# A layer's first four units on operands without the norm's inverse, and squares summed by full products with ones

### What does this kernel compute?

```python
def rms_norm(x, g):
    xf = x.astype(jnp.float32)
    y = xf * lax.rsqrt(jnp.mean(xf * xf, axis=-1, keepdims=True) + EPS)
    return (y * g.astype(jnp.float32)).astype(x.dtype)

# first block, its feed-forward and its last residual
v_ = rmsnorm(h, g_pre_mlp[i])
a = jax.nn.relu(jnp.einsum('bsd,df->bsf', v_, w_up[i]))
ff = jnp.einsum('bsf,fd->bsd', a * a, w_down[i])
h = h + rmsnorm(ff, g_post_mlp[i])
...
h = h + rmsnorm(gate * ple, g_post_ple[i])

# second block, for each of two layers
h = rms_norm(x, norm1_g[l])
u = h @ w_in[l]                      # first columns: values and gates of the convolution
y_a = conv_module(u_conv, ...)       # a * sigmoid(gt), causal convolution of 31 taps, layer norm
y_b = mla(...)
y_c = hgrn2(...)
gates = jax.nn.sigmoid(u_gate)
mix = gates[:, :, 0] * y_a + gates[:, :, 1] * y_b + gates[:, :, 2] * y_c
x = x + mix @ w_out[l]
h2 = rms_norm(x, norm2_g[l])
x = x + jnp.square(jax.nn.relu(h2 @ w_ff1[l])) @ w_ff2[l]
```

### Which lines change?

- The last residual pass before a layer (for layer 0 the one of the first block, for layer 1 the second product of layer 0's feed-forward) now also makes raw operands: ScalarE writes the leading part of the residual times the gain (`N1h`), VectorE the rest (`N1l`), without the inverse.
- The first four units of a layer (two gates, two values of the convolution) multiply these raw operands. VectorE and ScalarE put the inverse in afterwards: the gate is multiplied by it ahead of the sigmoid, the sigmoid by it again ahead of the value.
- The operands with the inverse (`HID`, `Uh`, `Ul2`), which all later units use, are made between these scalings.
- In layer 0, and in the feed-forward of the first block, the squares are summed by full products: a 128 x 128 matrix of ones times each tile of squares, step by step inside the first unit, into two banks (one for the first block). VectorE then multiplies the result by the identity and reduces it to the form the root reads (`diagonal_sums`). Layer 1 keeps the small products, now behind the first raw unit.
- The spread of the inverse stands in the middle of the second unit.

The declarations of `N1h`, `N1l` and two semaphores are left out.

```diff
@@ -751,16 +758,19 @@
                 if f >= 2:
                     pe.wait_ge(oT_ready[f % 2], n.next(oT_ready[f % 2]))
                 transposed(f % 2, [otok[:, b, f * P:(f + 1) * P] for b in range(QB)])
+            def unit_and_sums(acts, tok, squares):
+
+                for k in split_steps(split_chunk(), acts, tok, ready=u_ready):
+                    pe.wait_ge(tile_square, n.next(tile_square))
+                    for h in range(tok.parts):
+                        mm = pe.matmul(ps[:, 5 + 2 * h, 0:tok.width], ones[:, :], tok.part(squares[:, k, :], h),
+                                       start=(k == 0), stop=(k == KD - 1))
+                mm.then_inc(tile_sums, 1)
+
             def feed_forward(acts, tok, per, by_tile=False):
 
                 if by_tile:
-                    for k in split_steps(split_chunk(), acts, tok, ready=u_ready):
-                        pe.wait_ge(tile_square, n.next(tile_square))
-                        for i in range(tok.tiles):
-                            c = tok.start + i * tok.rows
-                            mm = pe.matmul(ps[0:tok.rows, 6, i:i + 1], HID[:, k, c:c + tok.rows], ones[:, 0:1],
-                                           start=(k == i == 0), stop=(k == KD - 1 and i == tok.tiles - 1))
-                    mm.then_inc(sums_done, 1)
+                    unit_and_sums(acts, tok, HID)
                 else:
                     split_project(acts, tok, 1, ready=u_ready)
                     sums(HID[:, 0, :], tok)
...
@@ -833,10 +843,16 @@
             pe.wait_ge(consts2_in, 16 * 5)
             for layer in range(LAYERS):
                 kept = kept_tokens(layer)
-                sums(M[:, 0, :], T2, M[:, KD - 1, :])
-                spread(T2)
+                N1k = [(N1h[:, k, :], N1l[:, k, :]) for k in range(KD)]
+                if layer == 0:
+                    unit_and_sums(N1k, T2, M)
+                else:
+                    split_project(N1k, T2, 1, ready=u_ready)
+                    sums(M[:, 0, :], T2, M[:, KD - 1, :])
+                split_unit(split_chunk(), N1k, T2, halfway=lambda: spread(T2))
+                split_project(N1k, T2, 2)
                 split_project(U2k, T2, 1, ready=u_ready)
-                split_project(U2k, T2, 8 - 1)
+                split_project(U2k, T2, 8 - 5)
                 split_project(U2k, kept, 8)
                 split_project(U2k, T2, 2 + 4)
                 pe.wait_ge(conv_ready, n.next(conv_ready))
...
@@ -1136,6 +1152,12 @@
             def square(dst, src, tok, k, ready, by=1, done=sq_ready):
                 act.wait_ge(ready, n.next(ready, by))
                 act.activation(tok.of(dst[:, k, :]), tok.of(src[:, k, :]), ACT.Square).then_inc(done, 1)
+
+            def raw_lead_and_square(layer, k, done):
+
+                act.wait_ge(h_ready, n.next(h_ready))
+                act.activation(N1h[:, k, :], H[:, k, :], ACT.Copy, scale=norm1_gain(layer, k)).then_inc(raw_lead, 1)
+                act.activation(M[:, k, :], H[:, k, :], ACT.Square).then_inc(done, 1)
 
             def summed_square(dst, src, tok, k, ready):
                 square(dst, src, tok, k, ready, done=last_square if k == KD - 1 else sq_ready)
...
@@ -1376,8 +1398,9 @@
             act.preload_act_table(ACT.Sqrt)
             root(T1)
             split_weights()
+            act.wait_ge(consts2_in, 16 * 5)
             for k in range(KD):
-                summed_square(M, H, T2, k, h_ready)
+                raw_lead_and_square(0, k, tile_square)
 
 
             for layer in range(LAYERS):
...
@@ -1386,10 +1409,26 @@
                     act.dma_start(mlaw[pair % 2], w_mla[bass.ds(layer * 4 + pair, 1)].rearrange("o p c -> p (o c)")).then_inc(mlaw_in[pair % 2], 16)
 
                 load_pair(0)
+
+                def scaled_sigmoid(t):
+                    act.wait_ge(x_ready, n.next(x_ready))
+                    act.activation(relu[:, t, :], relu[:, t, :], ACT.Sigmoid)
+                    act.drain().then_inc(sig_ready, 1)
+
+                b, done = take()
+                act.wait_ge(unit_done[b], done)
                 root(T2)
-                if layer > 0:
-                    split_weights()
-                split_inputs(HID, T2, whole_ready)
+                act.preload_act_table(ACT.Sigmoid)
+                split_weights()
+                scaled_sigmoid(0)
+                used_up()
+                for k in range(4):
+                    split_input(HID, T2, whole_ready, k)
+                used_up()
+                scaled_sigmoid(1)
+                for k in range(4, KD):
+                    split_input(HID, T2, whole_ready, k)
+                used_up()
                 act.wait_ge(lb_max_ready, n.next(lb_max_ready))
                 act.activation(lb_e, lb_e, ACT.Exp).then_inc(lb_exp_ready, 1)
                 act.preload_act_table(ACT.Sigmoid)
@@ -1407,7 +1446,7 @@
                 def queries(h):
                     evacuate(qg[h % 2], T2, ready=q_ready, split=True)
 
-                for c in range(CONV_TILES):
+                for c in range(2, CONV_TILES):
                     evacuate(relu[:, c % 2, :], T2, func=ACT.Sigmoid, ready=sig_ready, split=True)
                     used_up()
                 for m in range(KD):
...
@@ -1648,7 +1687,9 @@
                     used_up()
                     lead_and_square(Uh, v2[:, V2["norm2"] + k:V2["norm2"] + k + 1], kept, k)
                 root(kept)
-                feed_forward(kept, FF2_PER, (lambda k: summed_square(M, H, T2, k, h_ready)) if layer < LAYERS - 1 else None)
+                feed_forward(kept, FF2_PER, (lambda k: raw_lead_and_square(layer + 1, k, last_square if k == KD - 1 else sq_ready)) if layer < LAYERS - 1 else None)
+                if layer < LAYERS - 1:
+                    split_weights()
             for k in range(KD):
                 act.wait_ge(h_ready, n.next(h_ready))
                 act.dma_start(out[:, k, :], H[:, k, META:]).then_inc(out_done, 16)
...
@@ -1706,6 +1747,23 @@
                 dve.scalar_tensor_tensor(tok.of(rest[:, k, :]), tok.of(H[:, k, :]), gain, tok.of(lead[:, k, :].bitcast(F32)),
                                          ALU.mult, ALU.subtract).then_inc(u_ready, 1)
 
+            def rest_of_raw(layer, k):
+
+                dve.wait_ge(raw_lead, n.next(raw_lead))
+                dve.scalar_tensor_tensor(N1l[:, k, :], H[:, k, :], norm1_gain(layer, k), N1h[:, k, :].bitcast(F32),
+                                         ALU.mult, ALU.subtract).then_inc(u_ready, 1)
+
+            def sum_but_last(src, tok, k):
+
+                if k < KD - 1:
+                    add_square(src, tok, k)
+                if k == KD - 2:
+                    dve.drain().then_inc(sum_ready, 1)
+
+            def raw_and_square(layer, k):
+                rest_of_raw(layer, k)
+                sum_but_last(M, T2, k)
+
             def rest_and_square(lead, rest, gain, tok, k):
 
                 rest_of_product(lead, rest, gain, tok, k)
...
@@ -1726,6 +1784,18 @@
                 invert(tok)
                 dve.wait_ge(spread_done, n.next(spread_done))
                 return ps[:, 4:4 + tok.parts, 0:tok.width]
+
+            def diagonal_sums(tok):
+
+                dve.wait_ge(tile_sums, n.next(tile_sums))
+                each = tok.tiles // tok.parts
+                views = [ps[0:tok.rows, 5 + 2 * h, 0:tok.width].rearrange("p (i c) -> p i c", c=tok.rows) for h in range(tok.parts)]
+                for v in views:
+                    dve.tensor_tensor(v, v, ident[0:tok.rows, 0:tok.rows].unsqueeze(1).to_broadcast([tok.rows, each, tok.rows]), ALU.mult)
+                dve.drain()
+                for h, v in enumerate(views):
+                    dve.tensor_reduce(ps[0:tok.rows, 6, h * each:(h + 1) * each], v, AX, ALU.add)
+                dve.drain().then_inc(sums_done, 1)
 
             def feed_forward_root(tok):
 
...
@@ -1765,10 +1835,8 @@
                         dve.tensor_tensor(tok.of(dst[:, m, :]), tok.of(dst[:, m, :]), psum_of(b, tok), ALU.add).then_inc(unit_free[b], 1)
                         if last:
                             dve.drain().then_inc(done_tile, 1)
-                        if last and summed is not None and m < KD - 1:
-                            add_square(*summed, m)
-                        if last and summed is not None and m == KD - 2:
-                            dve.drain().then_inc(sum_ready, 1)
+                        if last and summed is not None:
+                            summed(m)
 
                 with n.loop(FF_GROUPS - 1, per):
                     group(False)
...
@@ -1966,9 +2034,10 @@
                 if k > 0:
                     rest_of_product(Uh, Ul1, col("g_pre_mlp", k - 1), T1, k - 1)
             rest_of_product(Uh, Ul1, col("g_pre_mlp", KD - 1), T1, KD - 1)
+            diagonal_sums(T1)
             feed_forward_root(T1)
             dve.wait_ge(m_zero, 1)
-            feed_forward(M, T1, FF_PER, m_ready, (U, T1))
```

(52 more changed lines are left out.)

### What does the profiler show before the change?

How to read it: one execution, slowest core, us unless ns; L and a number is a source line. 1 busy time by engine, 2 the same in 40 slices (tenths; PEclk the granted TensorE clock), 3 DMA queues, 4 the chain that set the end, 5 groups by cost and what they waited for, 6 DMA issues and landing times.

```text
span 2836.2 us, 43791 instructions
## 1 busy us (share of the span) xinstructions
PE 2710.9 (96%) x16720; PEld 2384.3 (84%) x16720; DVE 1360.0 (48%) x2045; ACT 971.8 (34%) x1546; POOL 916.1 (32%) x396
## 2 busy tenths in 40 slices
PE   7998999999789998999999999999998999999998
PEld 5787888887589998888999999999986777788887
DVE  5665433324469685443352232577774443533322
ACT  4445333323422333342332332323234342333322
POOL 2211344444224221111444444343221113444444
PEclk9998899999889999998999999999999999999999
DMA  4120132222212111101222222222111112222223
GB/s 148 63 83 28 62 109 97 96 92 93 67 58 94 57 53 55 38 30 38 90 83 95 91 89 89 87 90 82 53 53 49 36 37 68 89 97 93 93 96 111
DMA packets 61792, 215.07 MB, mean 76 GB/s; under 512 B 8144, under 2 KB 8144, under 8 KB 61648
## 3 DMA queue, kind: packets, MB, share of 16 engines
q1 hardware_dynamic: 56192, 198.80, 21.2%
q10 hardware_dynamic: 5024, 12.82, 1.4%
q0 software_dynamic: 432, 1.43, 0.2%
HBM read 210.85 MB, written 2.16 MB: 75 GB/s over the span
## 4 chain that ended last, share of the span: by engine, by line
issue 57%; POOLq 27%; PE 14%; DVE 1%; DVEq 0%; POOL 0%; ACT 0%; ACTq 0%
POOLq L527 26%; PE ps L585 5%; PE ps L586 5%; PE ps L587 5%; POOLq L114 1%; DVE H L1674 0%; DVE M L1782 0%; DVEq L1783 0%; POOLq L525 0%; DVEq L1701 0%; PE ps L614 0%; POOL M L532 0%; POOL wl L526 0%; PE ps L625 0%; DVE relu L1752 0%
## 5 line engine op out<-in xcount | busy, mean ns | idle before, releaser
L526 POOL TENSOR_TENSOR wl<-stage,wh 128x1024 fp32r<-128x1024 f32 x374 | 907.2, 2426 | 1883.1 <-ACT wh L1108 1882.5
L585 PE MATMUL ps<-Uh,wh 128*128 128x264 f32 (+1 forms) x2768 | 936.6, 338 | 25.5 <-DVE Ul L1677 16.3
L586 PE MATMUL ps<-Ul,wh 128*128 128x264 f32 (+1 forms) x2768 | 905.3, 327 | 0.0
L587 PE MATMUL ps<-Uh,wl 128*128 128x264 f32 (+1 forms) x2768 | 903.3, 326 | 0.0
L1108 ACT ACTIVATE wh<-stage 128x1024 fp32r<-128x1024 f32 x374 | 396.8, 1061 | 1375.1 <-PE ps L587 1367.0
L585 PEld LDWEIGHTS ps<-Uh,wh 128*128 128x128 f32 x2768 | 531.2, 192 | 84.1 <-issue 15.2
L587 PEld LDWEIGHTS ps<-Uh,wl 128*128 128x128 f32 x2768 | 529.0, 191 | 43.2
L586 PEld LDWEIGHTS ps<-Ul,wh 128*128 128x128 f32 x2768 | 531.5, 192 | 39.8 <-issue 1.9
L586 PE MATMUL ps<-HIDl,wh 128*128 128x512 f32 (+1 forms) x1024 | 347.6, 339 | 0.0
L587 PE MATMUL ps<-HIDh,wl 128*128 128x512 f32 (+1 forms) x1024 | 346.4, 338 | 0.0
L585 PE MATMUL ps<-HIDh,wh 128*128 128x512 f32 (+1 forms) x1024 | 346.3, 338 | 0.0
(11 more groups left out here) (310 smaller groups left out, 3323.1 us busy)
## 6 DMA issues: line engine op xcount, KB each, us to landing
stage<-w SPq DMA_DIRECT2D x374, 512.0 KB, 3.4
arena<-bias_rows ACTq DMA_DIRECT2D x16, 448.0 KB, 5.3
arena<-w_mla ACTq DMA_DIRECT2D x8, 384.0 KB, 3.1
H<-xT SPq DMA_DIRECT2D x8, 256.0 KB, 7.0
out<-H ACTq DMA_DIRECT2D x8, 256.0 KB, 2.8
arena<-pT SPq DMA_DIRECT2D x1, 512.0 KB, 8.2
arena<-pairs POOLq DMA_DIRECT2D x1, 512.0 KB, 4.0
arena<-causal POOLq DMA_DIRECT2D x1, 320.0 KB, 3.3
```

What stands on the lines that cost most here:

```text
L526: pool.tensor_tensor(wl[:, j, :], stage[:, j, :], wh[:, j, :].bitcast(F32), ALU.subtract).then_inc(w_split, 1)
L585: pe.matmul(dst, w_lead, tok.part(a_lead, h), start=(k == 0), stop=False)
L586: pe.matmul(dst, w_lead, tok.part(a_rest, h), start=False, stop=False)
L587: mm = pe.matmul(dst, w_rest, tok.part(a_lead, h), start=False, stop=(k == len(acts) - 1))
```

### How fast was the old version?

| what | value |
|---|---|
| median of 3 runs | 2840.57 us (2831.68 to 2843.19) |
| profiled execution | 2838.03 us, span 2836.2 us |
| mean granted TensorE clock | 0.964 |
| TensorE products (PE) busy | 2710.9 us, 96% of the span |
| TensorE weight loads (PEld) busy | 2384.3 us, 84% |
| VectorE (DVE) busy | 1360.0 us, 48% |
| ScalarE (ACT) busy | 971.8 us, 34% |
| GpSimd (POOL) busy | 916.1 us, 32% |

### What did the forecast say?

TensorE was taken to bound the kernel, except at a layer's entry, where it waits. Gains of 13 us (layer 0), 3 us (layer 1) and 2 us (first feed-forward) summed to 18 us: 2822 us, range 2811 to 2833.

### Faster or slower?

Change in run time: -0.28%.

The changed kernel takes 2832.53 us in the median of 22 runs (2822.43 to 2840.40), the kernel before 2840.02 us in 22 runs beside them (2829.32 to 2844.03). The ratio is 0.9972, with an interval of 0.9961 to 0.9984: 7.5 us faster, 0.28%. The forecast was 18 us and 2822 us, in a range of 2811 to 2833; the outcome "within 0.5%" had been given a chance of 0.2.

What follows compares the result with a forecast made beforehand.

Steps and rivals of the forecast that it cites:

- within 0.5%: Outcome for the whole kernel: time within 0.5% of before, chance 0.2; faster by over 0.5% had 0.75, slower 0.05.
- What TensorE gains: At the layers' entries: raw units fill TensorE's idle stretch, gaining 14 us in layer 0 and 6.5 us in layer 1.
- How much of it passes VectorE: Convolution on VectorE before the means: layer 0 begins it 8.7 us earlier and gains 13 us; layer 1 keeps 3 of 6.5.
- The first feed-forward: Full products with ones replace 64 instructions, raise the clock and finish the unit earlier, against 2.5 us on VectorE: 2 us gain.

### Why was the prediction right in direction and wrong in size?

**The main cause.** The change takes TensorE's idle time at the entries away, and most of that gain is given back because VectorE is held up by GpSimd's weight subtraction. With that subtraction cut to an eighth of its columns in the layers of both kernels, the changed kernel was 23.4 us faster than the kernel before (2800.96 against 2824.34 us); with the whole subtraction it is 7.5 us faster (2832.53 against 2840.02 us). So 15.9 us are lost to it. Most of them are lost at the entries: cutting the subtraction there, besides recurrence and attention, was worth another 10.9 us to the changed kernel (2811.82 less 2800.96; the layers' feed-forwards are cut with them too), and cutting it there alone was worth 15.2 us (2832.53 less 2817.37), while the kernel before gained nothing by it at the entries (its trace with the cut loses 1.6 us up to layer 0's convolution and 1.1 us in layer 1's entry). The parts overlap, so the division is rough.

**What TensorE gains: near.** The prediction took TensorE's idle stretch at a layer's entry for the cost, and gave 14 us for layer 0, 6.5 us for layer 1 and 2 us for the first feed-forward in TensorE's time, 22.5 together. In the changed kernel's trace the fifth unit of layer 0 ends at 813.0 instead of 829.1; 3.5 of these 16.1 us had come with it from the first block, so the entry gave 12.6 us. The fifth unit of layer 1 ends at 1848.5 instead of 1866.2, 17.8 us earlier with 9.9 brought along, so 7.8 us. The first feed-forward gave 4.1 us. That makes 24.5 us together. A unit was also taken at 5.5 us, from a count of 52 products in 6 us that includes those cut by the window's edges; it takes 5.80 us.

**How much of it passes VectorE: the step that failed.** The prediction named the scalings and lower bounds in VectorE's queue before the convolution, and put the time that GpSimd holds VectorE up there at nothing. It let the convolution of layer 0 begin 8.7 us earlier and the stage gain 13 us. The convolution began at 816.06 instead of 824.17, 8.1 us earlier, of which 3.5 us had come with it from the first block: the entry gave 4.6 us, and that 816.06 lies so near the 815.5 of the forecast is luck. By the means the stage had gained 8.0 us (11.5 less 3.5). Three instructions in that queue met a subtraction of GpSimd and took 1.2, 1.9 and 1.4 us more than their like, 4.5 us together. With the subtraction cut at the entries alone the convolution began at 812.19, 12.0 us earlier with 3.3 brought along, 8.7 us by the entry, and the stage gained 12.0 us by the means. In layer 1 the entry was forecast to give 3 us. It gave 1.1 us by the means, and 6.6 us with the cut at the entries; undisturbed, it had been taken too low.

These meetings are new. Before the change TensorE used up no weights in its idle stretch, so GpSimd had nothing to subtract: it stood idle for 19.72 us, until VectorE had done its scalings, and no VectorE instruction of that entry was stretched (nor in layer 1, where GpSimd was idle for 12.00 us). The change fills the stretch with units, each unit frees a weight chunk, and GpSimd subtracts while VectorE scales. VectorE and GpSimd in layer 0's entry, in the kernel before:

```profile
799.48 0.70 DVE L1677 SCALAR_TENSOR_TENSOR Ul<-HID,Uh 128x528 fp32r<-128x528 f32 x1
808.09 2.39 POOL L526 TENSOR_TENSOR wl<-stage,wh 128x1024 fp32r<-128x1024 f32 x1 [19.72 <-ACT wh L1108]
```

and in the changed kernel:

```profile
803.77 2.61 DVE L1718 SCALAR_TENSOR_TENSOR Ul<-HID,Uh 128x528 fp32r<-128x528 f32 x1
803.42 2.40 POOL L533 TENSOR_TENSOR wl<-stage,wh 128x1024 fp32r<-128x1024 f32 x1 [4.24 <-ACT wh L1124]
```

The change also took the slack away. VectorE had waited 10.89 us for TensorE ahead of its last instruction before the convolution; now that queue is full, and each hold-up counts.

**TensorE's own waits at the entry: missed.** The third and fourth value units are evicted at the convolution's taps 7 and 15. TensorE came to them earlier than VectorE did and waited 2.9 us in two places for them; with the cut at the entries it waited 0.3 us. It was no cause of its own, but VectorE's lateness passed on.

**Behind the entries: not in the prediction.** It carried the gain at the means straight to the end. In the profiled execution a lead of 11.7 us at 2018 us of the kernel before was 2.5 us at 2040. VectorE's instructions in the recurrence were held three times, 2.1 to 2.2 us each; TensorE ran out of work for 4.6 us and came back at half clock (0.50 from 2012 to 2021). With the subtraction cut in recurrence and attention no profiled execution shows such a stall, and that kernel's five times lie within 2.3 us, where the changed kernel's 22 spread over 18 us. TensorE's clock is a part of this cost, but not the start of it: nothing was changed there but GpSimd's work.

The SBUF — State Buffer page of the Trainium skill, section Who interferes with whom, says that VectorE and GpSimd share a pair of SBUF ports under an exclusive lock. A VectorE instruction with two SBUF inputs contends for it with a GpSimd instruction that reads SBUF, and the one that starts second stands still until the first is done. The trace agrees: every instruction of the changed kernel that was stretched by over 0.3 us ends 0.03 to 0.58 us behind the end of a subtraction. These two lines of the changed kernel's page (count, then busy time and mean of one, then idle time before) show both kinds:

```profile
L2182 DVE SCALAR_TENSOR_TENSOR ps<-arena,v,ps 128x528 f32<-128x528 f32 x232 | 167.9, 769 | 8.3
```

```profile
L1718 DVE SCALAR_TENSOR_TENSOR HIDl<-relu,HIDh 128x512 fp32r<-128x512 f32 (+1 forms) x96 | 165.6, 1725 | 158.1 <-ACT HIDh L1173 158.1
```

The convolution's instructions have one input in PSUM: 66 of the 232 ran wholly inside a subtraction and not one was longer than the others. VectorE's own subtraction in the feed-forwards has both inputs in SBUF, takes 0.69 us undisturbed, and 1.73 us in the mean of the 96; with GpSimd's work cut in the layers, the 64 that lie there took 0.70 us each in the mean.

**The first feed-forward: under its size in the forecast, and not settled in the time.** It was given 2 us, for a higher clock. The traces have 4.1 us: from 333 to 345 us the clock was 1.00 where it had stood at 0.50. It was not at 1.00 all along: from 324 to 327 us it was 0.76, from 327 to 330 us 0.67. With this part alone the kernel took 2839.63 us against 2839.20 us (ratio 0.9986 to 1.0023), and without it the changed kernel took 2827.43 us, less than with it. The profile of this part alone has two 9 us stalls, the one without it has none; whether this part makes them likelier, or that was chance, was not settled.

**What stays open.** What decides which of VectorE's instructions the subtraction meets, and so whether the stall comes, isn't shown. The cut also hands TensorE its weights some 2 us earlier. In the whole trace of the changed kernel TensorE's products waited 2.6 us for them, with the cut 0.7 us, so that can't carry the 15.9 us, but it was not separated by a run.

### What carries over to other kernels?

When a change fills an idle stretch of one engine, ask which engines feed it and will now work in that stretch too, and whom they disturb. When it moves work onto an engine that used to wait, price that work with the durations it has beside its neighbours, not with the shortest ones: look in the trace for instructions of one shape with two durations, and for what ran beside the long ones. A gain at one stage is worth what the next wait leaves of it, so follow the lead of one trace over the other through the whole kernel, at the same work item. Where times spread over more than the gain, find what makes the spread first; here cutting GpSimd's subtraction short was worth 15 us on the kernel before, twice what the change brought.

### What did the runs show of the hardware that was not expected?

- A VectorE instruction with four elements a partition took 1.54 us instead of 0.15 us when it met a GpSimd subtraction: what a hold-up costs depends on what is left of GpSimd's instruction, not on the size of the one held. All 168 VectorE instructions of the changed kernel's trace that took over 0.3 us more than the shortest of the same line, tiles and shape overlap such a subtraction, 218 us together; in the layers with the cut none is left.
- GpSimd was busy for 32% of the span, and in the profile of the kernel before TensorE's products waited for it 0.7 us and its weight loads 7.8 us in all. Cutting its work in the layers made that kernel 15 us faster all the same (2824.34 against 2839.20 us), and its 6 times lay within 6 us, where 23 of the uncut kernel lay within 20.
- At the first feed-forward TensorE stood at a granted clock of 0.50 from 333 to 345 us, though it was busy all the time, mostly with one-column products between its projections; with products of 512 columns in their place it was at 1.00.
